# Turning tiles by transposing transfers instead of by TensorE in a two-layer decoder trunk

**Trace summary.** One profiled execution on the slowest core, in us unless ns is written; L12 is line 12 of the kernel. 1 busy time (PEld: TensorE's weight loads), 2 busy tenths in 40 slices (PEclk: granted clock), 3 DMA queues, 4 the chain that ended last, 5 costly groups with the idle time before them and its releaser, 6 DMA issues.

```text
span 1847.7 us, 28041 instructions; the slowest of 8 cores (1842.7 to 1847.7 us)
## 1 busy us (share of the span) xinstructions
PE 1780.4 (96%) x9180; PEld 848.8 (46%) x9180; DVE 911.1 (49%) x1611; ACT 518.1 (28%) x954; POOL 631.1 (34%) x816
## 2 busy tenths in 40 slices
PE   4897999999999999999999999999999999999998
PEld 2443455544444444454444444444544444444443
DVE  3554555535343343276666666666762513314228
ACT  3356777310111101132222223223441010010113
POOL 4313455510000000057667666667871000000002
PEclk9898999999999999999999999999999999999999
DMA  8611002242122213112014014112122212121004
GB/s 228 113 28 35 1 13 35 46 75 46 31 44 41 49 37 57 29 18 41 1 24 75 6 19 75 24 15 55 35 44 49 46 29 40 35 46 23 1 1 183
DMA packets 23757, 82.99 MB, mean 45 GB/s; under 512 B 2880, under 2 KB 3136, under 8 KB 23616
## 3 DMA queue, kind: packets, MB, share of 16 engines
q0 software_dynamic: 16704, 60.82, 19.0%
q1 hardware_dynamic: 6624, 20.26, 3.5%
q10 hardware_dynamic: 288, 0.10, 0.0%
HBM read 133.60 MB, written 8.39 MB: 77 GB/s over the span
## 4 chain that ended last, share of the span: by engine, by line
PE 91%; DVE 3%; issue 2%; ACT 2%; DMA 1%; POOL 1%; ACTq 0%; POOLq 0%; DVEq 0%; SPq 0%
PE pm L557 84%; PE pm L562 2%; PE pm L739 1%; PE pm L734 1%; DMA h<-x 1%; DVE h L903 1%; PE pm L730 1%; POOL xn L1185 0%; DVE arena L1144 0%; DMA wring<-wtiles 0%; PE pm L721 0%; DVE hnT L934 0%; ACT arena L855 0%; ACT arena L836 0%; POOL nst L1163 0%
## 5 line engine op out<-in xcount | busy, mean ns | idle before, releaser
L557 PE MATMUL pm<-hnT,wring 128*128 128x512 bf16 x3968 | 884.0, 382 | 6.3 <-DVE hnT L934 5.2
L557 PEld LDWEIGHTS pm<-hnT,wring 128*128 128x128 bf16 x3968 | 389.6, 99 | 476.5 <-issue 22.2
L557 PE MATMUL pm<-wring,arena 128*128 128x512 bf16 x2176 | 495.8, 379 | 12.4 <-ACT arena L855 10.6
L903 DVE TENSOR_TENSOR h<-pm,h 128x512 f32<-128x512 f32 x416 | 286.8, 690 | 237.2 <-PE pm L557 234.9
L1039 DVE TENSOR_TENSOR arena<-pm,arena 128x512 bf16<-128x512 f32 x176 | 121.7, 692 | 458.7 <-PE pm L557 458.7
L557 PEld LDWEIGHTS pm<-wring,arena 128*128 128x128 bf16 x2176 | 211.5, 98 | 265.3 <-issue 14.6
L862 ACT ACTIVATE arena<-pm 128x512 f32<-128x512 f32 x176 | 105.1, 597 | 726.9 <-PE pm L557 726.9
L1154 POOL DMA_DIRECT2D wring<-wtiles x116 | 64.8, 562 | 699.1 <-PE pm L557 661.6
L557 PE MATMUL pm<-wring,hnT 128*128 128x512 bf16 x1280 | 299.8, 379 | 0.0
L557 PEld LDWEIGHTS pm<-wring,hnT 128*128 128x128 bf16 x1280 | 122.1, 98 | 133.3
L874 ACT ACTIVATE arena<-pm 128x512 bf16<-128x512 f32 x64 | 38.2, 597 | 284.4 <-PE pm L557 284.4
(11 more groups left out here) (111 smaller groups left out, 1267.6 us busy)
## 6 DMA issues: line engine op xcount, KB each, us to landing
wring<-wtiles POOLq DMA_DIRECT2D x116, 512.0 KB, 7.2
h<-x SPq DMA_DIRECT2D x16, 512.0 KB, 13.7
out<-arena SPq DMA_DIRECT2D x16, 512.0 KB, 2.7
xn<-positions SPq DMA_DIRECT2D x4, 256.0 KB, 4.7
arena<-ret_norm_w SPq DMA_DIRECT2D x4, 256.0 KB, 5.6
arena<-norm_final_w SPq DMA_DIRECT2D x1, 512.0 KB, 5.9
smask<-c_smask SPq DMA_DIRECT2D x1, 256.0 KB, 20.4
arena<-hgrn_norm_w SPq DMA_DIRECT2D x1, 256.0 KB, 20.6
```

The costliest lines, as they stand in the source:

```text
L557: mm = eng.matmul(out, lhsT=lhs[i], rhs=rhs[i], start=i == 0, stop=i == n - 1)
L903: bk.release(eng.tensor_tensor(out=hs, in0=bk.of(*use)[:, :], in1=hs, op=ALU.add), *use)
```

**Timings so far.**

| | before |
|---|---|
| time, median of 3 runs | 1848.05 us (1846.9 to 1848.34) |
| profiled execution, its own time | 1849.38 us |
| its span on the slowest core | 1847.7 us |
| TensorE busy | 1780.4 us (96%) |
| TensorE weight loads | 848.8 us (46%) |
| VectorE busy | 911.1 us (49%) |
| ScalarE busy | 518.1 us (28%) |
| GpSimd busy | 631.1 us (34%) |
| share of TensorE in the chain that ended last | 91% |

**Task.**

```python
# layer 0
hn = rmsnorm(h, norm_mix_w[0])
a, b, c, q, f, i, g = split(hn @ even_w_in)
y_conv = short_conv_mixer(a, b, c, conv_w)            # gated convolution, width 3
y_rec = hgrn2_mixer(q, f, i, g, lbs, norm_w)          # 4 heads, 128x128 state, gated, normed
h = h + concat(y_conv, y_rec) @ even_w_out
h = h + swiglu(rmsnorm(h, norm_ffn_w[0]))             # hidden 2816
# layer 1
hn = rmsnorm(h, norm_mix_w[1])
q, k, v, g = split(hn @ odd_w_in)                     # q, k 1024; v, g 2048 wide
y = groupnorm(retention(rotary(q), rotary(k), v)) * silu(g)   # 4 heads, chunks of 128
h = h + y @ odd_w_out
h = h + swiglu(rmsnorm(h, norm_ffn_w[1]))
return rmsnorm(h, norm_final_w)
```

**Change tried.** The tiles of the norms F0, RT and F1 and all gated outputs are turned by SyncE's transposing transfers from SBUF to SBUF; EV stays on TensorE. The norm's transfer writes hnT, and VectorE then multiplies in place. The output product of the retention comes three tiles after the scores instead of two, with a third buffer for the turned output, and the retention has one more step; F1's norm starts a step later. PSUM banks that the transposes held join the rotation. At the start, the first weights are issued one ahead of each of x's first tiles' arrivals, x's later tiles wait for an x tile instead of a weight, and the next nine weights are issued after the last EV tile is scaled.

```diff
-            if s[0] == "scale" and s[2] >= 8:
-                yield ("load", 1 if s[2] < T - 1 else 2)
+            if s[0] == "scale" and s[2] == T - 1:
+                yield ("load", 9)
...
-    for n in range(NT + 2):
+    for n in range(NT + 3):
         if np1.n < T + 3:
             yield from np1.step()
-        if n >= NT - T + 3:
+        if n >= NT - T + 4:
             yield from npg.step()
...
-        if n >= 2:
-            yield ("ret_flip", n - 2)
         if 1 <= n <= NT:
             yield ("ret_norm", n - 1)
+            yield ("ret_turn", n - 1)
...
-        if n >= 2:
-            yield ("ret_out", n - 2, 0)
+        if n >= 3:
+            yield ("ret_out", n - 3, 0)
         yield from rotary(n)
-        if n >= 2:
-            yield ("ret_out", n - 2, 1)
+        if n >= 3:
+            yield ("ret_out", n - 3, 1)
...
+    def turned(p, t):
+        if p == EV:
+            return bk.filled("flip", EV, t)
+        return hn_in[t % NXN], hn_in[t % NXN].at(p, t)
...
-            elif s[0] == "flip":
+            elif s[0] == "flip" and s[1] == EV:
...
-            elif s[0] == "yflip":
-                t = s[1]
-                pt = bk.take(pe, bank7(), "yflip", t)[:, :].bitcast(BF16)
-                pe.wait_ge(*bk.freed("o", t))
-                flip(pt, y_c[t % 2], 4, ("yflip", t))
...
-            elif s[0] == "ret_flip":
-                n = s[1]
-                pt = bk.take(pe, 6, "ry_flip", n)[:, 0:256].bitcast(BF16)
-                pe.wait_ge(ys_ok, ys_ok.at(n))
-                flip(pt, y_sb[n % 2], 4, ("ry_flip", n))
...
-                pe.wait_ge(*bk.freed("ry_flip", n))
+                pe.wait_ge(yt_in[n % 3], yt_in[n % 3].at(n))
...
 VectorE, "flip":
+                to = hnT[:, :, t * 128:(t + 1) * 128]
+                dve.wait_ge(*turned(p, t))
+                src = bk.of("flip", p, t)[:, :].bitcast(BF16).rearrange("p (k c) -> p k c", k=KD) if p == EV else to
+                op = eng.tensor_tensor(out=to, in0=src, in1=nw[p].unsqueeze(2).to_broadcast([128, KD, 128]), op=ALU.mult)
...
 GpSimd:
-        pool.wait_ge(x_in[1], 16)
-        issued = load_weights(issued, 3)
+        for i in range(3):
+            if i > 0:
+                pool.wait_ge(x_in[i - 1], 16)
+            issued = load_weights(issued, i + 1)
...
                 if t >= NXN:
-                    pool.wait_ge(*bk.filled("flip", p, t - NXN))
+                    pool.wait_ge(*turned(p, t - NXN))
...
 SyncE:
             if t == TPG:
-                sp.wait_ge(*w_at(("a", 0)))
+                sp.wait_ge(x_in[2], 16)
...
+        for s in order:
+            if s[0] == "yflip":
+                t = s[1]
+                sp.wait_ge(*bk.freed("o", t))
+                if t >= 2:
+                    sp.wait_ge(*bk.filled("mix_out", t - 2, 1))
+                mx_in[t % 2].mark(eng.dma_start_transpose(out=mixt[t % 2], in_=y_c[t % 2]), t, by=16)
+            elif s[0] == "flip" and s[1] > EV:
+                _, p, t = s
+                sp.wait_ge(*xn_ready(p, t))
+                if p == F0:
+                    sp.wait_ge(*bk.filled("V", t))
+                elif p == RT:
+                    sp.wait_ge(*bk.filled("ffu", 0, 3, 5, NG - 1))
+                else:
+                    sp.wait_ge(*bk.filled("ret_g", NT - T + t))
+                hn_in[t % NXN].mark(eng.dma_start_transpose(out=hnT[:, :, t * 128:(t + 1) * 128], in_=xn[t % NXN][:]), p, t, by=16)
...
+            elif s[0] == "ret_turn":
+                n = s[1]
+                sp.wait_ge(ys_ok, ys_ok.at(n))
+                if n >= 3:
+                    sp.wait_ge(*bk.filled("ret_out", n - 3, 1))
+                yt_in[n % 3].mark(eng.dma_start_transpose(out=yT[n % 3], in_=y_sb[n % 2]), n, by=16)
```

More of the change, by code:

```diff
@@ L337, in program_steps @@
                 yield ("used", [(nm, n // T, i) for nm in ("rv", "rg") for i in range(2)])
-        if n >= 2:
-            yield ("ret_out", n - 2, 0)
+        if n >= 3:
+            yield ("ret_out", n - 3, 0)
         yield from rotary(n)
-        if n >= 2:
-            yield ("ret_out", n - 2, 1)
-            if (n - 2) % T == T - 1:
-                yield ("used", [("ro", (n - 2) // T, i) for i in range(2)])
+        if n >= 3:
+            yield ("ret_out", n - 3, 1)
+            if (n - 3) % T == T - 1:
+                yield ("used", [("ro", (n - 3) // T, i) for i in range(2)])
     def final(t):
@@ L474, in emit @@
     rvec = AR.f(16)
+    yT.append(AR.b(512).rearrange("p (j c) -> p j c", j=4))
     AR.reset()
@@ L488, in emit @@
     rnw_in = [sig("rnw_in%d" % i) for i in range(2)]
+    hn_in = [sig("hn_in%d" % i) for i in range(NXN)]
+    yt_in = [sig("yt_in%d" % i) for i in range(3)]
+    mx_in = [sig("mx_in%d" % i) for i in range(2)]
+    hn_ok = sig("hn_ok")
     out_done = [sig("out_done%d" % i) for i in range(NOT)]
@@ L525, in xn_ready, with hn_ready @@
         return (xn_dve, xn_dve.at(t)) if p == EV and t < TPG else (xn_ok, xn_ok.at(p, t))
+    def turned(p, t):
+        if p == EV:
+            return bk.filled("flip", EV, t)
+        return hn_in[t % NXN], hn_in[t % NXN].at(p, t)
+    def hn_ready(p, t):
+        if p == EV:
+            return bk.freed("flip", EV, t)
+        return hn_ok, hn_ok.at(p, t)
     def unit(u):
@@ L531, in tensor_program @@
         pe = Engine(eng)
[L532 to L540, removed]
+        rot = {"any": 0, "rec": 0, "ret": 0}
         def bank8():
@@ L551, in bank_ret @@
             rot["ret"] += 1
-            return (0, 1, 5)[(rot["ret"] - 1) % 3]
+            return (0, 1, 5, 6)[(rot["ret"] - 1) % 4]
         def project(out, lhs, rhs, use):
@@ L574, in tensor_program @@
                 stage = s[0]
-            elif s[0] == "flip":
+            elif s[0] == "flip" and s[1] == EV:
                 _, p, t = s
-                pt = bk.take(pe, {"even": bank8, "recurrence": bank7, "ffn": bank2, "retention": lambda: 6}[stage](), "flip", p, t)
+                pt = bk.take(pe, bank8(), "flip", p, t)
                 pe.wait_ge(ident_ok, ident_ok.at())
@@ L583, in tensor_program @@
                 cp, g, ci = unit(u)
-                pe.wait_ge(*bk.freed("flip", EV, g * TPG + TPG - 1))
+                pe.wait_ge(*hn_ready(EV, g * TPG + TPG - 1))
                 for nm in "acb":
@@ L664, in tensor_program @@
                     w_done[("eo", i)] = ("mix_out", t, half)
-                pe.wait_ge(*bk.freed("yflip", t))
+                pe.wait_ge(mx_in[t % 2], mx_in[t % 2].at(t))
                 project(p[:, :], [mixc[:, j, t * 128:(t + 1) * 128] for j in range(4)] + [mixt[t % 2][:, j, :] for j in range(4)],
@@ L671, in tensor_program @@
                 cs = slice(ci * 128, (ci + 1) * 128)
-                pe.wait_ge(*bk.freed("flip", F0 if l == 0 else F1, g * TPG + TPG - 1))
+                pe.wait_ge(*hn_ready(F0 if l == 0 else F1, g * TPG + TPG - 1))
                 for nm in ("ffg", "ffu"):
                     w = w_cols((nm, l, jp))
-                    p = bk.take(pe, bank6(), nm, l, gi, c, g)
+                    p = bk.take(pe, bank8(), nm, l, gi, c, g)
                     pe.wait_ge(*w_at((nm, l, jp)))
@@ L683, in tensor_program @@
                 for half in range(2):
-                    p = bk.take(pe, bank6(), "down", l, gi, t, half)
+                    p = bk.take(pe, bank8(), "down", l, gi, t, half)
                     for j in range(nk):
@@ L696, in tensor_program @@
                 tag = ("r" + "qk"[part // 2], hh)
-                pe.wait_ge(*bk.freed("flip", RT, g * TPG + TPG - 1))
-                p = bk.take(pe, bank6() if stage == "ffn" else bank_ret(), "rotary", G_, part)
+                pe.wait_ge(*hn_ready(RT, g * TPG + TPG - 1))
+                p = bk.take(pe, bank8() if stage == "ffn" else bank_ret(), "rotary", G_, part)
                 pe.wait_ge(*w_at(tag))
@@ L707, in tensor_program @@
                 p = bk.take(pe, bank_ret(), s[0], n)
-                pe.wait_ge(*bk.freed("flip", RT, t))
+                pe.wait_ge(*hn_ready(RT, t))
                 for i in range(2):
@@ L753, in tensor_program @@
                     w_done[("ro", hh, i)] = ("ret_out", n, half)
-                project(p[:, :], [yT[n % 2][:, j, :] for j in range(4)],
+                project(p[:, :], [yT[n % 3][:, j, :] for j in range(4)],
                         [w_rows(("ro", hh, j // 2))[:, j % 2, half * 512:(half + 1) * 512] for j in range(4)],
@@ L850, in scalar_program @@
                     junk_last = head_sq, head_sq.mark(sq, t, hh)
[L851 to L856, removed]
             elif s[0] == "gate_up":
@@ L874, in scalar_program @@
                 bk.release(eng.activation(out=V_sb[n % 2], in_=bk.of("ret_v", n)[:, :], func=AF.Copy, scale=1.0), "ret_v", n)
[L875 to L880, removed]
             elif s[0] == "ret_norm":
@@ L931, in vector_program @@
                 _, p, t = s
[L932 to L936, removed]
+                to = hnT[:, :, t * 128:(t + 1) * 128]
+                dve.wait_ge(*turned(p, t))
```

(57 more changed lines are left out.)

**Outcome.** Change in run time: +2.6%.

The changed kernel takes 1896.85 us (median of four executions), 1896.3 us in the execution that the profile shows, with a span of 1894.8 us on its slowest core. In some executions, of the kernel before too, cores of one die were granted a lower clock and the kernel took longer; the ratios leave those that are clearly longer out (here one of 2128.25 us; the other three took 1894.33 to 1897.39). Against the kernel before, the ratio is 1.0264 (95% interval 1.0249 to 1.0278): 2.6% slower.

A forecast was written before the change was run, and what follows sets the result against it. TensorE was taken to bound the kernel, busy 1780.4 of 1847.7 us. 1848 - 38.7 (transposes) + 5 (stalls) - 4 (start) gave 1810 us, rounded, with 1788 to 1850 us in 8 of 10 cases.

The forecast's parts named there:

- The removed transposes: TensorE, norm tiles and gated outputs: 704 transposes go, at 0.055 us each, shortening the kernel by 38.7 us.
- I allow 5 us for stalls there and at the stage borders: Layer 1's first norm and the stage borders: new waits for transposing transfers cost 5 us in all.
- how long a transfer takes: Transposing transfers, in no row: set beside the plain SyncE transfer of the same 256 KB, which lands in 4.7 us.
- The tight place: Layer 1's first norm: 16 tiles turned during 16 down steps of 2.6 us each, with three buffers.
- The start: Kernel start, TensorE idle 25 of 60 us: weights issued at once and x before later weights give 4 us back.
- The named way to slower: Layer 1's first sixteen tiles and last twelve retention steps: queue held 10 or 5 us per transfer, 140 us stalls, about 1945.

The follow-up runs named there:

- the kernel with only the ring broken: Against the changed kernel, SyncE issues each F1 norm tile's transfer one step earlier than VectorE multiplies it; 1884.66 us, ratio 1.0163 (1.0066 to 1.0260).

**Why the prediction was wrong.**

The forecast was 1810 us, from 38.7 us of transposes removed, 4 us back at the start, and 5 us of new stalls. Measured were 1896.85.

**The main cause.** Two waits that the norms' transfers brought made TensorE stand still, and each costs about as much as all the transposes gave. First, in layer 1's last norm, which runs beside the end of the retention, the transfer of a norm tile became a link between one retention tile's gated output and the next one's statistics: SyncE issues it behind the gated output, VectorE multiplies it ahead of the statistics, and both keep their order. There a step took 10.9 us instead of 8.2, and more where weights came in. With the transfer issued one step earlier, and nothing else changed, the median span of the cores fell from 1892.5 to 1856.7 us. Second, a transposing transfer that meets weight loads lands when they do, after 10 to 16 us instead of 3.1, and the loads start at just the borders where the tiles are turned. With those refills also held until the last tile was turned, the median span fell further to 1819.5 us, and the kernel took 1823.49 us for 1848 before.

**The removed transposes were priced well.** With both waits taken out, TensorE is busy 1746.0 us for 1780.4 before, at nearly the same mean clock (0.987 on that core, 0.988 before): 34.4 us, for 38.7 forecast.

**The step that failed** is "I allow 5 us for stalls there and at the stage borders". TensorE's idle time grew by 65.1 us (132.4 for 67.3). With both waits taken out it grew by 8.6 (1821.9 - 1746.0 = 75.9), so the allowance left out these two waits and little else. It rested on how long a transfer takes, and that was estimated too high, 4.7 us for 3.1. What it left out is what stands before and behind the transfer in the in-order programs, and what else is on the DMA engines at that moment. The tight place was also misplaced in part: the forecast looked at layer 1's first norm, where it put a tile every 2.6 us. There 15 of 16 transfers landed in 3.0 to 3.4 us; one met three weight loads, took 13.8 us and held TensorE for 8.0. The ring was at layer 1's second norm, where each step seemed to have time to spare.

**The lost clock** was in no term. Behind the stalls the granted clock fell to 0.88 to 0.91 in stretches of 100 us that had 0.98 to 1.00 before, so that TensorE's busy time fell by 18.0 us and not by 34.4. The missing 16.4 us are the stalls' second price: the same 8476 instructions ran longer. Eight products that take 1.89 us at full clock (2.4 GHz) took 3.00 us right after the wait of 4.23 us, in a stretch that the trace has at half (1.2 GHz). Together, 65.1 - 18.0 = 47.1 us, which is the difference of the spans.

**The start** was to give 4 us back and cost about 4. VectorE's last product of the convolution comes at 153.1 us at the median of the cores, for 149.1 before. The first weights are now loaded beside x, and x's fourth tile landed 18.9 us into the span on the slowest core, for 12.1 on the slowest core before. TensorE's waits for the first four normed tiles grew from 15.5 to 19.2 us in all. No run undid the start alone. On the slowest cores of the two profiles this doesn't show, because core 4 of the kernel before was as late (153.2 us).

**The named way to slower** had the right place in part, the wrong reason. It had the queue held for 10 us by each tile; SyncE mostly issues one in 1.25 us, and it lands in 3.1. Its step of 8.7 us was 8.3 before (424.2 us for 51 tiles on core 4). It had the last twelve retention steps at 15 us; they took about 12 (143.4 us on core 4), because of the order of two queues and of weights, which the landing of one plain transfer can't show.

**The rest of the change is a gain.** With the norms' tiles turned by TensorE again, and the gated outputs still turned by transfers three tiles behind, the kernel took 1833.86 us, a ratio of 0.9923 (0.9905 to 0.9941) to the kernel before, the costly start included.

**What to carry to other kernels.**

When work moves from an engine to a transfer, its duration is the smaller question. Follow the issuing engine's program backwards and the consuming engine's program forwards, and see whether the next issue depends on what stands behind the consumer's wait. If so, the landing is paid in every step, and one step more between issue and use takes it out. A transfer that TensorE will soon need should not be under way when a burst of weight loads starts. Hold the burst by a semaphore of the last such transfer and not by its place in a program, since an engine with little to do runs ahead to it: here, moving the loads to a later place gained nothing, and the wait on the semaphore gained 37 us at the median of the cores. And price a stall of TensorE above its length, because the clock may fall behind it.

**What the runs showed of the hardware.**

A transposing transfer from SBUF to SBUF landed in 3.0 to 3.1 us for 128 x 1024 bf16 and mostly in 2.3 for 128 x 512, alone on the DMA engines. The Trainium skill, page "Advanced Engine Details and Errata", section "X-Bar Transpose (TRN2)", calls transposing transfers as fast as plain ones; alone, this case agrees, with 3.0 to 3.7 us for the seven plain transfers of 256 KB that met no other. Beside weight loads both are slower. The transposing one's landing goes by the number of loads: 3.1 us with none, 10 to 16 with three or four, 25 with eight. Plain ones of 256 KB took 3 to 10 us with two to four loads under way, but no run matches the two kinds in how long they overlap the loads. The packets were of 256 bytes against 4 KB, and for a part of one flight they alternated one for one (111 to 111 and 112 to 112 in 2 us).

SyncE itself is held up by transposing transfers: the issue of a norm tile's takes it 1.25 us, and 8.6 us at the longest, when an earlier one was still under way.

In the kernel with only the ring broken, core 2 was granted 0.81 of the clock, for 100 us in which TensorE was busy for 99.3, while core 4 of the same execution had 1.00 (2.4 GHz). Between the same two weight loads of the first FFN the first took 254.5 us and the other 236.6. Why that core was granted less, no run shows.
